# Expert weights in units of 2 MiB with 11 places, value products with the values held still, and the pass table from a product of its own

**Profile.** The page is one execution under the profiler, slowest core; times in us unless marked ns, Lnnn a source line. Parts: engine busy times, 40 slices in busy tenths (PEclk is TensorE's granted clock), DMA queues, the critical chain, the costliest instruction groups (busy, mean ns, idle before and its releaser), DMA issues.

```text
span 1085.0 us, 17265 instructions
## 1 busy us (share of the span) xinstructions
PE 912.4 (84%) x6801; PEld 365.9 (34%) x6801; DVE 226.7 (21%) x670; ACT 283.5 (26%) x456; POOL 14.3 (1%) x36
## 2 busy tenths in 40 slices
PE   7999999999996996666679999998788675665997
PEld 4556553333331331122123333333233121111332
DVE  3245432122221111111112221122112110011222
ACT  1223233323321321111113333233223111111232
POOL 1200000000000000000000000000000000000000
PEclk9999989999997997878899999999899878788899
DMA  9963259999999999999999999999999999999995
GB/s 321 409 279 155 88 199 385 422 419 421 421 421 421 421 421 421 421 421 420 421 422 421 420 422 421 422 420 422 422 420 421 422 420 421 422 420 422 421 420 220
DMA packets 64384, 421.21 MB, mean 388 GB/s; under 512 B 8012, under 2 KB 9192, under 8 KB 15176
## 3 DMA queue, kind: packets, MB, share of 16 engines
q1 hardware_dynamic: 62656, 419.80, 93.9%
q10 hardware_dynamic: 1672, 0.62, 0.2%
HBM read 419.35 MB, written 1.05 MB: 387 GB/s over the span
## 4 chain that ended last, share of the span: by engine, by line
PE 41%; DMA 30%; SPq 19%; ACT 5%; DVE 3%; issue 2%; DVEq 0%; ACTq 0%; POOL 0%
DMA ring<-w_up 25%; SPq L388 19%; PE bank L886 16%; PE bank L902 9%; PE bank L689 4%; ACT L624 3%; DMA ring<-w_down 3%; DMA wout_a<-w_up 2%; PE bank L831 2%; PE sums L689 2%; PE bank L755 1%; PE sums L755 1%; DVE wout_a L1256 1%; DVE wout_a L1259 1%; ACT wout_a L624 1%
## 5 line engine op out<-in xcount | busy, mean ns | idle before, releaser
L886 PE MATMUL bank<-ring,wout_a 128*32 128x512 f32 x2792 | 399.3, 666 | 130.1 <-DMA ring<-w_up 109.3
L886 PEld LDWEIGHTS bank<-ring,wout_a 128*32 128x32 f32 x2792 | 116.6, 117 | 396.4 <-issue 394.2
L902 PE MATMUL bank<-ring,wout_a 128*32 128x512 f32 x1424 | 167.3, 600 | 19.4 <-DVE wout_a L1259 14.2
L1247 DVE TENSOR_TENSOR wout_a<-bank,qT_a 128x512 f32<-128x512 f32 x48 | 33.2, 692 | 699.2 <-PE bank L915 699.2
L621 ACT ACTIVATE wout_a<-bank 128x512 f32<-128x512 f32 x48 | 28.7, 597 | 428.9 <-PE bank L886 428.9
L932 PE MATMUL sums<-wout_a 64*128 64x512 f32 x384 | 95.4, 615 | 0.8 <-ACT wout_a L628 0.8
L902 PEld LDWEIGHTS bank<-ring,wout_a 128*32 128x32 f32 x1424 | 48.9, 110 | 104.2 <-issue 63.9
L628 ACT ACTIVATE wout_a<-bank 128x512 f32<-128x512 f32 x48 | 28.7, 598 | 191.8 <-PE bank L902 191.8
L621 ACT ACT_TABLE_LOAD x48 | 61.6, 1283 | 8.1 <-DVE tab L1219 7.2
L624 ACT ACT_TABLE_LOAD x48 | 61.6, 1283 | 0.9
L831 PE MATMUL bank<-xs,wout_a 128*32 128x256 f32 x784 | 57.3, 406 | 0.7 <-DVE wout_a L1181 0.7
(11 more groups left out here) (183 smaller groups left out, 560.8 us busy)
## 6 DMA issues: line engine op xcount, KB each, us to landing
ring<-w_gate SPq DMA_DIRECT2D x128, 1024.0 KB, 26.6
ring<-w_down SPq DMA_DIRECT2D x117, 1024.0 KB, 26.1
ring<-w_up SPq DMA_DIRECT2D x105, 1024.0 KB, 26.9
acc<-w_up SPq DMA_DIRECT2D x12, 1024.0 KB, 26.9
wout_a<-w_up SPq DMA_DIRECT2D x11, 1024.0 KB, 27.0
ring<-w_in SPq DMA_DIRECT2D x9, 1024.0 KB, 14.3
wout_a<-w_down SPq DMA_DIRECT2D x6, 1024.0 KB, 25.6
acc<-w_down SPq DMA_DIRECT2D x5, 1024.0 KB, 26.7
```

What stands on the lines that cost most here:

```text
L886: last = pe.matmul(banks[ROWS_BANK][q * SLOTS:(q + 1) * SLOTS, :], x_k, unit(e, 2 * j + side)[:, at:at + 512], start=(k == 0), stop=(k == ...
L902: last = pe.matmul(banks[Y_BANK][q * SLOTS:(q + 1) * SLOTS, :], act_t[:, act_at(k):act_at(k) + SLOTS], unit(e, u)[:, at:at + 512], start=( ...
L1247: dve.tensor_tensor(gu.rearrange("p (b s) -> p b s", s=SLOTS), banks[TURNED_BANK][:, :].rearrange("p (b s) -> p b s", s=SLOTS), bias_e[:, ...
```

**Timings so far.**

| what | value |
|---|---|
| time, median of 3 | 1087.97 us (1085.31 to 1089.04) |
| the profiled execution | 1086.84 us, span 1085.0 us |
| moved by DMA | 421.21 MB, mean 388 GB/s |
| TensorE busy | 912.4 us (84%) |
| ScalarE busy | 283.5 us (26%) |
| VectorE busy | 226.7 us (21%) |
| GB/s in the first ten of 40 slices | 321 409 279 155 88 199 385 422 419 421 |
| GB/s in the last three slices | 421 420 220 |

**Task.**

```python
h  = RMSNorm(x)
[qA|kA|vA|qB|kB|vB] = h @ W_in
oA = grid GQA: 8 query heads, 2 key heads, RMS q/k norm, 2-D rotary, dense attention
oB = dilated sliding-window attention: 8 heads, three branches merged by their denominators
x  = x + concat(RMSNorm(oA), RMSNorm(oB)) @ W_out
x  = x + MoE(RMSNorm(x))
out = RMSNorm(x)

def moe_ffn(h, ...):
    logits = h @ w_router + b_router
    top_vals, top_idx = lax.top_k(logits, TOP_K)          # 4 of 32 experts
    gates = softmax(top_vals)
...
    def expert_block(args):
        e, toks, wts = args
        xb = h[toks]
        g = xb @ w_gate[e] + b_gate[e]
        u = xb @ w_up[e] + b_up[e]
        g = jnp.minimum(g, 7.0)
        u = jnp.clip(u, -7.0, 7.0)
        act = (u + 1.0) * (g * jax.nn.sigmoid(1.702 * g))
        return (act @ w_down[e] + b_down[e]) * wts[:, None]
```

**Change tried.**

- Weights are loaded in units of 4 rows by 1024 numbers a partition (2 MiB, 16 KB in one piece for each partition) instead of 2 rows (1 MiB, 8 KB), 6 units an expert, 11 places. The places that take units during the first part are released under conditions of their own for each unit. The order of the rows in the gathered, turned and activation tiles follows the new layout.
- The value products of the attention hold the values in the array and stream the probabilities (256 columns), so that their result comes out turned; ScalarE copies it to SBUF and TensorE turns it back by two transposes.
- The work around it is ordered anew: both turned outputs and one chunk of the output projection stand between other steps, and the first 128 tokens of the residual are turned before the second 128 are ready.
- The gather leaves its two halves of tokens apart, in four products of 512 columns, and a product with a stacked identity adds and turns them at once.
- The pass table comes from a product of its own right behind the counts, not from the products of the picks.
- ScalarE does one small Sigmoid ahead of the pass loop.

```diff
--- before.py
+++ after.py
@@ -47,10 +47,11 @@
 
 MAX_PASSES = E + SEQ * TOP_K // SLOTS - 1
 TABLE = MAX_PASSES + 1
-UNITS = 12
-RING = 20
-PLACES = RING + 2
-UNIT = 2 * F
+UNITS = 6
+PLACES = 11
+HALF = 2 * F
+UNIT = 4 * F
+ROWS = 4
 MOST = SEQ // SLOTS
 NOT_ROUTED = -16384.0
 HIGH = 3.0e38
...
@@ -118,6 +120,7 @@
     c[:, C_NUM:C_NUM + TABLE] = np.arange(TABLE)
     c[:, C_FULL:C_FULL + MOST] = np.arange(MOST) * SLOTS
     c[:, C_FULL] = -1.0
+    c[:, C_FOLD_TWO:C_FOLD_TWO + 2 * SLOTS] = np.tile(np.eye(2 * SLOTS), (TC, 1))
     c[:, C_IOTA_UP:C_IOTA_UP + SLOTS] = np.arange(SLOTS) - NOT_ROUTED
     c[:, C_FOLD:C_FOLD + E] = np.tile(np.eye(E), (4, 1))
     pos = np.arange(SEQ)
@@ -154,15 +157,17 @@
             return ctx.enter_context(nc.semaphore(name))
 
 
-        ring = sb("ring", [P, RING * UNIT])
-        wout_a = sb("wout_a", [P, KC - 2, D])
-        acc = sb("acc", [P, TC, D])
+        ring = sb("ring", [P, (PLACES - 1) * UNIT])
+        late = sb("late", [P, UNIT])
+        acc = late[:, 0:HALF].rearrange("p (c d) -> p c d", c=TC)
+        wout_first = late[:, HALF:2 * HALF].rearrange("p (k n) -> p k n", n=D)
+        wout_a = sb("wout_a", [P, KC - 4, D])
         xs = sb("xs", [P, TC, D])
 
         def in_place(u, at, *dims):
 
             n = int(np.prod(dims))
-            v = ring[:, u * UNIT + at:u * UNIT + at + n]
+            v = ring[:, u * HALF + at:u * HALF + at + n]
             if len(dims) == 1:
                 return v
             if len(dims) == 2:
...
@@ -278,19 +287,15 @@
 
         def place(n):
 
-            if n < 15:
+            if n < PLACES - 1:
                 return ring[:, n * UNIT:(n + 1) * UNIT]
-            if n == 15:
-                return wo_flat[:, 0:UNIT]
-            if n < PLACES - 1:
-                return ring[:, (n - 1) * UNIT:n * UNIT]
-            return acc[:, :, :].rearrange("p c d -> p (c d)")
+            return late[:, :]
 
         def unit(e, u):
             return place((e * UNITS + u) % PLACES)
 
         def w_in_unit(u):
-            return place(4 + u)
+            return ring[:, (4 + u) * HALF:(5 + u) * HALF]
 
 
         x_in = [sem(f"x_in{c}") for c in range(TC)]
...
@@ -367,26 +373,27 @@
 
         block = ctx.enter_context(nc.Block())
 
-        def in_twos_out(t):
-
-            return t.rearrange("r (j k p) -> r j k p", k=2, p=P)
-
-        def in_twos(t):
-
-            return t.rearrange("r (j p k) -> r j k p", k=2, p=P)
+        def by_row_out(t):
+
+            return t.rearrange("r (k p) -> r k p", k=ROWS)
+
+        def by_row(t):
+
+            return t.rearrange("r (p k) -> r k p", k=ROWS)
 
         def rows_of(b, m):
 
-            return b[:, m // 2 * 2 * P:(m // 2 + 1) * 2 * P].rearrange("e (p k) -> e k p", k=2)[:, m % 2, :]
-
-        w_by_unit = [(w, 2 * j) for j in range(4) for w in (w_gate, w_up)] + [(w_down, 2 * j) for j in range(4)]
+            return b[:, m // ROWS * ROWS * P:(m // ROWS + 1) * ROWS * P]\
+                .rearrange("e (p k) -> e k p", k=ROWS)[:, m % ROWS, :]
+
+        w_by_unit = [(w_gate, 0), (w_up, 0), (w_gate, ROWS), (w_up, ROWS), (w_down, 0), (w_down, ROWS)]
 
         def load_unit(sp, e, u):
 
 
             w, k = w_by_unit[u]
-            sp.dma_start(unit(e, u).rearrange("p (k n) -> p k n", k=2),
-                         w[0, e, k * P:(k + 2) * P, :].rearrange("(p k) n -> p k n", p=P)).then_inc(unit_in[u], 16)
+            sp.dma_start(unit(e, u).rearrange("p (k n) -> p k n", k=ROWS),
+                         w[0, e, k * P:(k + ROWS) * P, :].rearrange("(p k) n -> p k n", p=P)).then_inc(unit_in[u], 16)
 
 
         @block.sync
...
@@ -404,28 +411,28 @@
                 if u0 == 0:
                     sp.dma_start(cst[:, P:], consts[:, P:]).then_inc(cst_in, 16)
             for i in range(4):
-                sp.dma_start(wout_a[:, 2 * i:2 * i + 2, :] if i < 3 else wout_b,
+                sp.dma_start((wout_first, wout_a[:, 0:2, :], wout_a[:, 2:4, :], wout_b)[i],
                              w_out[0, 2 * i * P:2 * (i + 1) * P, :]
                              .rearrange("(k p) n -> p k n", p=P)).then_inc(wout_in[i], 16)
-            for u in range(4):
-                load_unit(sp, 0, u)
-            for g, (_, _, width, u0) in enumerate(PROJ):
-                sp.wait_ge(proj_done, 2 * g + 2)
-                for j in range(KC * width // UNIT):
-                    e, u = divmod(4 + u0 + j, UNITS)
-                    if e:
-                        sp.wait_ge(unit_in[u], 16 * e)
-                    load_unit(sp, e, u)
-
-            for n, (done, value) in enumerate(((qk_turned, 7), (qk_turned, 7), (oproj_done, 4), (pv_done, len(PAIRS)),
-                                               (oproj_done, 8), (lgT_done, 1), (lgT_done, 1), (sq_done, 8),
-                                               (residual_done, TC))):
-                e, u = divmod(13 + n, UNITS)
-                sp.wait_ge(done, value)
-                if done is residual_done:
-                    sp.wait_ge(xs_done, TC)
-                sp.wait_ge(unit_in[u], 16 * e)
+            def load_early(n, *waits):
+                e, u = divmod(n, UNITS)
+                for done, value in waits:
+                    sp.wait_ge(done, value)
+                if e:
+                    sp.wait_ge(unit_in[u], 16 * e)
                 load_unit(sp, e, u)
+
+            load_early(0)
+            load_early(1)
+            load_early(2, (proj_done, 2))
+            load_early(3, (proj_done, 6))
+            load_early(4, (proj_done, 8))
+            load_early(5, (proj_done, 10))
+            load_early(6, (qk_turned, 7))
+            load_early(7, (pv_done, len(PAIRS)))
+            load_early(8, (oproj_done, 8), (lgT_done, 1))
+            load_early(9, (sq_done, 8))
+            load_early(10, (residual_done, TC), (xs_done, TC))
             sp.wait_ge(tab_ready, 1)
 
             freed, upto = -1, None
...
@@ -565,7 +572,14 @@
                         act.wait_ge(sq_done, 2 + 2 * half + c)
                     sum_squares(o[:, c, half * 512:(half + 1) * 512], part2[:, :], 2 + 2 * half + c)
 
+            def outputs_out(i):
+
+                act.wait_ge(pv_done, i + 1)
+                act.activation(oT, banks[O_BANK[i % 2]][:, 0:SEQ], ACT.Copy).then_inc(oT_ready, 1)
+
             for i in range(len(PAIRS)):
+                if i >= 1:
+                    outputs_out(i - 1)
                 if i == A_PAIRS:
                     qk_copy(5)
                     qk_copy(6)
@@ -581,6 +595,7 @@
                     qk_copy(3)
                     qk_copy(4)
 
+            outputs_out(len(PAIRS) - 1)
             squares_of_outputs(1)
             act.dma_start(bu, b_up[0]).then_inc(bu_in, 16)
             act.dma_start(bg, b_gate[0]).then_inc(bg_in, 16)
@@ -610,15 +625,16 @@
             last.then_inc(bias_ready, 1)
             def rows_out(n):
                 act.wait_ge(gathered, n)
-                act.activation(in_twos_out(xrow), in_twos(banks[X_BANK][:, 0:256]), ACT.Copy).then_inc(xrow_ready, 1)
-
+                act.activation(by_row_out(xrow), by_row(banks[X_BANK][:, :]), ACT.Copy).then_inc(xrow_ready, 1)
+
+            act.activation(blank[:, :], nv0[:, :], ACT.Sigmoid)
             rows_out(1)
             act.wait_ge(tab_ready, 1)
             passes = act.value_load(tab[0:1, E:1 + E], min_val=1, max_val=MAX_PASSES)
 
             def one_pass(p):
-                act.wait_ge(unit_used[7], p + 1)
-                act.activation(in_twos_out(gurow), in_twos(banks[ROWS_BANK][:, :]), ACT.Copy).then_inc(gurow_ready, 1)
+                act.wait_ge(unit_used[3], p + 1)
+                act.activation(by_row_out(gurow), by_row(banks[ROWS_BANK][:, :]), ACT.Copy).then_inc(gurow_ready, 1)
                 rows_out(p + 2)
                 act.wait_ge(gate_clamped, p + 1)
                 act.activation(sg, g_part, ACT.Sigmoid, scale=ALPHA).then_inc(sig_ready, 1)
...
@@ -733,29 +749,38 @@
             def weigh_values(i):
                 if i >= 2:
                     pe.wait_ge(o_ready, i - 1)
-                for j, h in enumerate(PAIRS[i]):
-                    pe.wait_ge(probTa_ready if j == 0 else probTb_ready, i + 1)
-                    vh = h // GROUP_A if h < HEADS_A else KV_A + h - HEADS_A
-                    for c in range(TC):
-                        for kc in range(TC):
-                            last = pe.matmul(banks[O_BANK[i % 2]][:, c * P + j * HD:c * P + (j + 1) * HD],
-                                             probT[:, j, kc, c * P:(c + 1) * P], vv[:, kc, vh * HD:(vh + 1) * HD],
-                                             start=(kc == 0), stop=(kc == TC - 1))
+                pe.wait_ge(probTa_ready, i + 1)
+                pe.wait_ge(probTb_ready, i + 1)
+                for kc in range(TC):
+                    for j, h in enumerate(PAIRS[i]):
+                        vh = h // GROUP_A if h < HEADS_A else KV_A + h - HEADS_A
```

(111 more changed lines are left out.)

**Outcome.** Change in run time: -0.16%.

The changed kernel took 1085.87 us (median of 20), the kernel before 1087.20 us in the same runs: ratio 0.9984, 95% interval 0.9978 to 0.9991. It is faster by 0.16%, about 1.7 us, where 8 us were forecast; the time lies inside the range, near its upper end. The profiled execution has a span of 1084.0 us, against 1085.0.

The account below looks back on a forecast made before the run. The prediction took the expert stage to be bound by its weight stream. From 1088.0 us it took 4.5 for the head start, 2.7 for the pieces and 1 for the tail, giving about 1080, range 1068 to 1087.

Parts of the forecast that it names:

- the head start: Before the expert stage: attention and early turning save 7.5 us; net of later-queued units the weight stream ends 4.5 us earlier.
- the pieces: Weight loads in 16 KB pieces: 0.3% more rate, 2.7 us, since 4 KB pieces at 50 to 60 us already ran at 421 GB/s.
- the tail: Last five passes: 6.4 us shorter without table loads, but they meet the last transfer and a larger last unit; net 1 us.
- the opposite case: Expert stage: 2 MiB granules free places too late when passes share an expert, stream gets gaps, near 1094 us; slower chance 0.07.
- the price of the table loads: In each expert pass: loads of 1.28 us probably go, shortening the five passes at the end by 6.4 us.

**Why the prediction was right on the stream and wrong on the sum.**

**The main cause.** The 16 KB pieces made the weight stream 1.4% faster (427 for 421 GB/s), and two other parts of the same change gave about nine tenths of its worth back: places that come free in granules of 2 MiB, and a longer turning of the tokens, which lengthens each pass of TensorE. With 8 KB pieces and all else as changed, the kernel took 1094.8 us, 1.0053 of the kernel before, where the whole change is at 0.9984. With that kernel's units loaded and released in halves, still in 8 KB pieces, the ratio fell to 1.0021; with the old gather and turning put back into the changed kernel it fell to 0.9954. The attention, pass table and early Sigmoid alone, in the kernel before, gave 0.9989. If the terms are taken as additive:

| part | of the time |
|---|---|
| attention, pass table, Sigmoid | -0.11% |
| 2 MiB granule of loading and release | +0.32% |
| new gather and turning | +0.30% |
| 16 KB pieces | -0.69% |
| sum; measured | -0.18%; -0.16% |

Each term is good to 0.2 or 0.3%, so the sum fits better than it has to; the first term is not told from nothing. The forecast's own sum had 4.5 us for the head start, 2.7 us for the pieces, 1 us for the tail, and nothing for the granule or the longer turning: it named the granule only as the opposite case.

**What bounds the kernel.** The forecast said that the weight stream sets the expert stage. Right, with one thing left out: the stream can be 22 MiB ahead of TensorE and no more. Expert 2 has 69 tokens, three passes, and holds its places until the third. At 226 us the kernel before had just issued the next load (225.2 us) as its queue ran out; the rate dipped only to 410 GB/s. So it lost next to nothing there. From there the end is the release of expert 2's places plus the rest at full rate, and what the stream gained earlier is gone. The kernel before with only the attention, pass table and Sigmoid of the change shows it: expert 0 began 3 us sooner, and the stream then stood for 4.3 us ahead of the same release.

**The head start.** Forecast: a first part shorter by 7.5 us, hence a stream ending 4.5 us sooner. This step failed twice. Its size: the router product's loads were issued at 144.57 us instead of 147.64, 3 us sooner and not 7.5; a pair of heads took 6.80 instead of 7.36 us (0.56 saved, 0.8 forecast), because eight value products and their turning replaced 1.93 us by 1.23 and the output projection beside them grew from 3.49 to 3.63 us. And its use: expert 0 began at 157.26 us, before at 157.40, so the 3 us were gone by then; by 165 us the changed kernel had moved as much as the old one (241 and 240 GB/s over 165 us, 39.8 and 39.6 MB); and its third pass of expert 2 started at 227.61, not 222.66 us. Three things lie in this, as the profiles have them. TensorE's granted clock was 0.50, the lower of its two levels (1.2 and 2.4 GHz), both in 150 to 155 and in 155 to 160 us (before, 0.77 and 0.55). Ahead of expert 1 TensorE paused for 3.4 us, which the kernel before does not, and the products behind the pause took 8.77 us in place of 6.87, again at the lower clock:

```profile
180.64 8.77 PE L926 MATMUL bank<-ring,wout_a 128*32 128x512 f32 x64 [3.39 <-DMA ring<-w_up]
```

And each of the passes was 0.27 us longer. Only the last has the same size in every pass. The clock and the pause differ from kernel to kernel: three more kernels with the same attention, units and places were profiled, and their third pass of expert 2 began at 222.20 us (8 KB pieces), 224.14 (loads in halves) and 225.15 (old gather and turning). The two rows here are of the changed kernel and of the one that differs from it only in its 8 KB pieces:

```profile
155.00:160.00 5.00, 5.00 (x27) 2.45 (x30) 2.16 (x8) 0.00 (x0) 0.00 (x0) 0.50 1.02 429
```

```profile
155.00:160.00 5.00, 5.00 (x46) 2.14 (x42) 1.10 (x3) 0.00 (x0) 0.00 (x0) 0.96 1.01 419
```

TensorE had waited several times around the router before its clock fell (busy for 4.24 of the 5 us from 140 to 145), but in the kernel with 8 KB pieces it had waited more (4.13), so these waits do not tell why the clock stayed low longer in one of them.

In time, the kernel before with the attention, pass table and Sigmoid alone was 0.11% faster (1.2 us, not told from nothing), where the forecast had 4.5 us.

The Trainium skill ("TensorE: Matmul & The Clock Gate", "What's actually happening") says that the lower clock is the default and that activity lifts it. The run without the adding of the results agrees: with a wait of up to 1.4 us before the down products their 3.6 us became 5.3 in many passes, and the kernel with less work took 1093.6 us.

**The pieces.** Forecast 0.3% of rate, 2.7 us; it was 1.4%, and the pieces alone are worth 0.69% of the time, 7.5 us. This term was mis-sized by a misreading. I read 421 GB/s at 50 to 60 us as the rate of 4 KB pieces. But transfers landed about 15 us after their issue there, and the output projection's 4 KB pieces had been issued from 24 to 29 us: at 50 us the weights' own 8 KB pieces were landing, and the changed kernel shows 428 in the same stretch. The trace has it piece by piece: a piece of 8 KB kept its DMA engine for 312 ns (median), one of 16 KB for 613 ns, 1.8% less for the same bytes. From the release near 230 us to the last weights that TensorE waited for, the changed kernel took 1000.95 - 231.4 = 769.6 us and the old one 1003.57 - 225.2 = 778.4. The rates alone would make that 10.9 us shorter; it was 8.8, since smaller gaps followed at later experts with several passes. And 6.2 us had been lost at the release itself: 2.6 us were left. Of the 6.2 us, 4.95 are the later third pass. The rest goes with the granule: with 2 MiB places 32 products have to end before the first is free, 3.4 us into the pass (half of the 6.87 us of its 64 products), and with 1 MiB places 16 of them, 1.7 us.

The Trainium skill ("DMA: Bandwidth & Descriptors", "Where 436 GB/s comes from") puts the ceiling of the SBUF ports at 435 GB/s. As an estimate from that figure, the change moved the stream from 97% to 98% of it. The trace agrees in that no slice of 27 us of any run here went above 430 GB/s; single stretches of 5 us read up to 439, where the engines' share reads 1.03.

**The tail.** Forecast 1 us shorter, measured 1.6 longer in the profiles (83.05 us from the last weights awaited to the end, 81.43 before). The rise in what is left on the last unit was foreseen as 0.9 us and was 1.4 (5.05 for 3.64 us, both in part at the lower clock). What failed is the price of the table loads: 1.28 us of them stood in each pass's chain, they are gone (ScalarE's busy time fell from 283.5 to 175.2 us), and the pass became longer, 15.03 for 14.76 us. The changed kernel with the old gather and turning, which has no table loads either, had passes of 14.81 us: as long as before. The chain of waits ran through the load, but the load ran beside VectorE's work on the same data, as one pass of the kernel before shows:

```profile
216.08 1.28 ACT L624 ACT_TABLE_LOAD   x1
216.98 0.29 DVE L1252 TENSOR_SCALAR wout_a<-wout_a 128x256 f32<-128x256 f32 x1
217.38 0.42 ACT L624 ACTIVATE wout_a<-wout_a 128x256 f32<-128x256 f32 x1
```

The Sigmoid needs what VectorE finished at 216.98 + 0.29 = 217.27 us, and it began at 217.38: without the load it could have begun some 0.1 us sooner, so the loads cost next to nothing. The turning with the stacked identity (0.84 us for 0.22) is on TensorE's path; 0.30 us of the 0.62 took the place of TensorE's wait for VectorE, which is why the pass grew by less. The Trainium skill ("ScalarE: Activation LUTs", "What ACT_TABLE_LOAD costs") gives about 1283 ns for the load and 1380 ns more for a drain. The trace agrees with the first; by the old kernel's rows the next activation began 0.02 us after the load, so the second did not show.

**The opposite case.** The forecast named the granule as the way to be slower and put it at 1094 us with a chance of 7%. The mechanism came: the stream got the gaps. What kept the time down was a rate gain nearly five times as large as assumed. That the time fell inside the range is in part luck. A kernel with that granule and without that gain took 1094.8 us, but that match is luck too, since the longer turning is in it; the granule alone is worth about 3.5 us.

**Left open.** What the pause ahead of expert 1 is. It is in all kernels with the new pass table (1.9 to 5.4 us) and costs part of the head start: in the kernel before with the attention, pass table and Sigmoid alone it was 1.9 us, and 1.7 of the 3 us of head start were left at the third pass of expert 2. Also open is how often a run has the low clock from 155 to 160 us, as each kernel has one profile. An instruction transfer (0.02 MB) begins in the pause:

```profile
q8 instruction: 1, 0.02, 2.0%
```

(queue, count, MB, share; 176.5 to 179.5 us of the changed kernel). The kernel before has one there as well, without a pause, so this is a guess; the profile's own releaser, a weight transfer issued at 167.47 us, is of expert 2 and can't be it. Nothing was run on it.

**What to carry to other kernels.**

A stream that fills a fixed number of places has checkpoints: an item that is used several times holds its places until the last use, and what was gained ahead of it is lost there. Look in the trace for the moment at which the queue of issued loads comes closest to running out, and price a change by when the next place is released there and by the bytes that are left, not by a head start. Larger units pay twice for their better pieces, in a later release and in more work behind the last arrival. Here 16 KB pieces with release in smaller parts were not run, so whether the gain can be had without the cost is not shown.

**What was not expected of the hardware.**

- A contiguous piece of 16 KB for each partition ran at 427 GB/s, one of 8 KB at 421, with one core in use and the queue full (1.4% more).
- Taking 1.92 us of products out of a pass made two kernels slower: the old one by 0.75%, the changed one by 0.70% (from 0.9984 to 1.0054). The products had filled a wait, and with the wait open TensorE's clock fell in many passes (32 products in 5.3 us, not 3.6).
- TensorE's granted clock ahead of the expert stage differed between two kernels that differ only in the size of the pieces: 0.50 and 0.96 from 155 to 160 us, one profile of each.
